# Mixture of 16 experts by group: one group over all tokens, the other three over gathered tokens

### What is the reference?

```python
def hier_moe(x, w_group, b_group, w_router, b_router, w_gate, w_up, w_down):
    probs_g = softmax(xf @ w_group + b_group)              # 4 groups
    p_top, g_idx = lax.top_k(probs_g, 1)                   # one group for each token
    logits_e = (xf @ w_router + b_router).reshape(T, 4, 4)
    in_group = take_along_axis(logits_e, g_idx)            # the 4 experts of that group
    w_top, e_local = lax.top_k(softmax(in_group), 2)       # two of them
    ...
    gates = ...                                            # [tokens, 16], zero for all others
    h = silu(einsum('td,edf->tef', xf, w_gate)) * einsum('td,edf->tef', xf, w_up)
    y = einsum('tef,efd->td', h * gates[:, :, None], w_down)
```

### What does the change do?

SP now loads the experts in an order that the routing gives: the groups are sorted by the number of their tokens, the largest first. Units of the stage are thus loaded only after the routing, by an index that SP reads into four registers (`value_load`). Experts 0 to 3 of this order are computed over all 256 tokens as before, with the gates of their group only. The other three groups can hold at most 128, 85 and 64 tokens; these are gathered: VectorE writes selection matrices SEL of zeros and ones (tokens by 277 slots), TensorE multiplies the normalised activations by them in float32, ScalarE scales the result (XGF), and both split it. In gate and up of these experts the gathered tokens are the stationary side and the weights the moving one (`gathered_cols`), the result is multiplied by a gate for each slot, turned back by TensorE (`hidden_turned`), split, and multiplied by down into PSUM banks 2 and 3 (`gathered_rows`). After the fourth expert of a group, its sum is split (`group_high`, `group_low`) and added to Y by products with the turned selection (`scatter`). The loops of the stage are written out in place of hardware loops. The order around the change, cut to its core; `hidden`, `silu`, `product`, `split` and `used` of ScalarE and VectorE do for a narrow group what they did before, on at most 256 columns and with `cap` partitions:

```diff
             def moe(layer):
-                def expert(w, k):
-                    def at(e):
-                        if isinstance(e, int):
-                            return w[layer, e].rearrange("(k p) n -> p k n", p=P)
-                        return w[layer, bass.ds(e, 1)].rearrange("e (k p) n -> p (e k) n", p=P)
-                    return at
-                ffn(expert(a["w_gate"], KC), expert(a["w_up"], KC), expert(a["w_down"], 2), EXPERTS, 0)
+                sp.wait_ge(s["gi_ready"], layer + 1)
+                first = [sp.value_load(GI[0:1, p:p+1], min_val=0, max_val=EXPERTS - 4) for p in range(4)]
+                def expert(w, c, k, cols):
+                    load(w[layer, bass.ds(first[c // 4] + c % 4, 1)].rearrange("e (k p) n -> p (e k) n", p=P), k, cols)
+                for c in range(EXPERTS + 1):
+                    if c < EXPERTS:
+                        expert(a["w_gate"], c, KC, UC)
+                        expert(a["w_up"], c, KC, UC)
+                    if c:
+                        expert(a["w_down"], c - 1, 2, D)
...
-        GB = ar(0, EXPERTS, S)
+        GB = ar(0, 4, S)
+        CAPS = [S, P, S // 3, S // 4]
+        OFFS = [None, 0, P, P + S // 3]
+        SLOTS = sum(CAPS[1:])
+        SEL = ar(2048, NT, SLOTS)
+        XGF = ar(3072, KC, SLOTS)
...
+            def gathered_cols(bank, p, mid=None):
+                slot = unit()
+                cap = CAPS[p]
+                xh, xl = gathered(0, p), gathered(1, p)
+                for k in range(KC):
+                    if mid is not None and k == KC // 2:
+                        mid()
+                    w = slice(k * UC, (k + 1) * UC)
+                    o = PB[0:cap, bank, 0:UC]
+                    pe.matmul(o, xh[:, k, :], HI[:, slot, w], start=k == 0, stop=False)
+                    pe.matmul(o, xh[:, k, :], LO[:, slot, w], start=False, stop=False)
+                    mm = pe.matmul(o, xl[:, k, :], HI[:, slot, w], start=False, stop=k == KC - 1)
+                mm.then_inc(s["w_used"], 1)
+            def gathered_rows(c):
+                slot = unit()
+                cap = CAPS[c // 4]
+                for k in range(2):
+                    for h in range(2):
+                        w = slice(k * D + h * 512, k * D + h * 512 + 512)
+                        mm = split_product(PB[0:cap, 2 + h, :], HH[:, k, 0:cap], HL[:, k, 0:cap],
+                                           HI[:, slot, w], LO[:, slot, w], c % 4 == 0 and k == 0, c % 4 == 3 and k == 1)
+                mm.then_inc(s["w_used"], 1)
+            def hidden_turned(c, p=None):
+                cap = CAPS[c // 4]
+                pe.wait_ge(s["h_mul"], n.next("hm"))
+                if p is not None:
+                    selection_turned(p)
+                for j in range(2):
+                    mm = pe.transpose(PB[:, 1, j * P:j * P + cap], HT[0:cap, j * P:(j + 1) * P], IDENT[0:cap, 0:cap])
+                mm.then_inc(s["ht_full"], 1)
...
+            def scatter(p):
+                cap = CAPS[p]
+                pe.wait_ge(s["yg_lo"], n.next("yg"))
+                pe.wait_ge(s["st_ready"], n.at("st") + p)
+                for t in range(NT):
+                    for h in range(2):
+                        w = slice(h * 512, (h + 1) * 512)
+                        for z in range(2):
+                            mm = pe.matmul(Y[:, t, w], SELT[p][0:cap, t * P:(t + 1) * P], YG[z][0:cap, w],
+                                           start=False, stop=p == 3 and z == 1)
+                    if p == 3:
+                        mm.then_inc(s["y_last" if t else "y_tile"], 1)
             def moe(layer):
                 pe.wait_ge(s["rw_in"], 16 * 4)
+                if layer == 0:
+                    pe.matmul(Y[:, 1, 0:P], ONES[:, :], TRIL[:, :], start=True, stop=True)
...
-                    mm = pe.matmul(Y[0:20, 0, 0:S], RWR[:, layer, k, :], TMP[k // 2][:, (k % 2) * S:(k % 2 + 1) * S],
-                                   start=k == 0, stop=k == KC - 1)
+                    for t in range(NT):
+                        mm = pe.matmul(Y[:, 0, t * 512:t * 512 + 20],
+                                       TMP[k // 2][:, (k % 2) * S + t * P:(k % 2) * S + (t + 1) * P], RWR[:, layer, k, :],
+                                       start=k == 0, stop=k == KC - 1)
                 mm.then_inc(s["rt_full"], 1)
+                pe.wait_ge(s["oh_ready"], layer + 1)
+                for t in range(NT):
+                    pe.matmul(Y[:, 0, 64:68], ONES[:, :], OH[:, t, :], start=t == 0, stop=t == 1)
...
+                for b in (2, 3):
+                    claim(b, counted=False)
+                pe.wait_ge(s["sel_ready"], layer + 1)
+                x0 = KC * layer
+                for k in range(KC):
+                    if k >= 2:
+                        pe.wait_ge(s["xg_f"], x0 + k - 1)
+                    for t in range(NT):
+                        mm = pe.matmul(PB[:, 2 + k % 2, 0:SLOTS], XN[:, t, k * P:(k + 1) * P], SEL[:, t, :],
+                                       start=t == 0, stop=t == 1)
+                    mm.then_inc(s["xg_full"], 1)
+                pe.wait_ge(s["gt_ready"], layer + 1)
+                for t in range(NT):
+                    mm = pe.transpose(Y[0:4, 1, t * P:(t + 1) * P], SM[:, 64 + t * 16:68 + t * 16], IDENT[:, :])
                 mm.then_inc(s["rt_full"], 1)
-                f = ffn(EXPERTS, 0)
-                next(f)
-                pe.wait_ge(s["gt_ready"], layer + 1)
...
+                pe.wait_ge(s["xg_f"], x0 + KC - 1)
+                for p in range(1, 4):
+                    for t in range(NT):
+                        mm = pe.matmul(PB[0:CAPS[p], 2, 4 * p:4 * p + 4], SEL[:, t, OFFS[p]:OFFS[p] + CAPS[p]], F1[:, t, :],
+                                       start=t == 0, stop=t == 1)
+                mm.then_inc(s["gw_full"], 1)
+                for c in range(EXPERTS + 1):
+                    if 0 < c <= 4:
+                        pe.wait_ge(s["h_mul"], n.next("hm"))
+                    if c < 4:
+                        claim(0)
+                        cols_T(0, new=c == 0)
+                        if c == 0:
+                            read(1)
+                        cols_T(1)
+                    elif c < EXPERTS:
+                        if c in (4, 8, 12):
+                            pe.wait_ge(s["xg_lo"], 3 * layer + c // 4)
+                        def mid():
+                            hidden_turned(c - 1, c - 4 if c < 8 else None)
+                        claim(0)
+                        gathered_cols(0, c // 4, mid if c > 4 else None)
+                        if c > 4:
+                            pe.wait_ge(s["h_lo"], n.next("h"))
+                            if c < 8:
+                                pe.wait_ge(s["st_ready"], n.at("st") + c - 4)
+                        gathered_cols(1, c // 4)
+                    else:
+                        hidden_turned(c - 1)
+                        pe.wait_ge(s["h_lo"], n.next("h"))
+                    if c == 9 or c == 13:
+                        scatter(c // 4 - 1)
...
+                    if 0 < c <= 4:
+                        pe.wait_ge(s["h_lo"], n.next("h"))
+                        rows(HH, HL, 0, c == 1, False)
+                    elif c > 4:
+                        if c == 5:
+                            pe.wait_ge(s["gw_sb"], layer + 1)
+                        gathered_rows(c - 1)
+                scatter(3)
...
+                def group_high(p):
+                    act.activation(YG[0][0:CAPS[p], :], PB[0:CAPS[p], 2:4, :].rearrange("p a b -> p (a b)"), ACT.Copy)\
+                        .then_inc(s["yg_hi"], 1)
                 act.wait_ge(s["r_dve"], n.next("rd"))
                 act.activation(SM[:, 128:136], SM[:, 128:136], ACT.Exp).then_inc(s["r_act"], 1)
+                gather_scaled((0, 1))
                 act.wait_ge(s["r_dve"], n.next("rd"))
                 act.activation(SM[:, 190:192], SM[:, 190:192], ACT.Exp).then_inc(s["r_act"], 1)
-                ffn(EXPERTS, 0, True)
+                split()
+                gather_scaled(range(2, KC))
+                table(SILU_SET)
+                split(2)
+                for c in range(EXPERTS):
+                    if c > 4:
+                        if c < 8:
+                            p = c - 4
+                            act.wait_ge(s["ht_full"], n.at("htf") + 1)
+                            act.activation(SELT[p][0:CAPS[p], :], PB[0:CAPS[p], 1, S:2 * S], ACT.Copy).then_inc(s["st_ready"], 1)
+                        hidden(c - 1)
+                    silu(c)
+                    if c == 1:
+                        hidden(0)
+                    used()
+                    split()
+                    if c:
+                        used()
+                        if 0 < c < 4:
+                            hidden(c)
+                        if c % 4 == 0 and c > 4:
+                            group_high(c // 4 - 1)
+                        if c < EXPERTS - 1:
```

(117 more changed lines are left out.)

142 lines of the change are left out of this document (100 added, 42 removed).

### What does the profiler show before the change?

One profiled execution on the slowest core, in us unless ns is written; L12 is line 12 of the kernel. 1 busy time (PEld: TensorE's weight loads), 2 busy tenths in 40 slices (PEclk: granted clock), 3 DMA queues, 4 the chain that ended last, 5 costly groups with the idle time before them and its releaser, 6 DMA issues.

```text
span 1934.2 us, 31040 instructions
## 1 busy us (share of the span) xinstructions
PE 1851.9 (96%) x12912; PEld 1722.8 (89%) x12912; DVE 1052.8 (54%) x1033; ACT 851.9 (44%) x885; POOL 90.6 (5%) x123
## 2 busy tenths in 40 slices
PE   6998899999999899999999998999999999989998
PEld 6996799999887799999899998799989998979997
DVE  4764655555755655555654556444455455655444
ACT  4554443433554443433534366433453435344343
POOL 7000011000300020000000000000000000000000
PEclk9999999999999999999999999999999999999999
DMA  7532556555431556555555534255546554645552
GB/s 223 175 132 87 174 165 205 191 178 195 154 130 44 175 176 215 187 182 173 167 187 189 172 117 147 78 186 193 181 144 197 187 182 138 211 131 196 177 192 87
DMA packets 236856, 320.12 MB, mean 166 GB/s; under 512 B 5537, under 2 KB 210704, under 8 KB 236528
## 3 DMA queue, kind: packets, MB, share of 16 engines
q1 hardware_dynamic: 234080, 309.09, 49.3%
q0 software_dynamic: 2704, 10.00, 1.7%
HBM read 317.98 MB, written 1.08 MB: 165 GB/s over the span
## 4 chain that ended last, share of the span: by engine, by line
PE 87%; DVE 5%; ACT 4%; DMA 2%; issue 1%; SPq 0%; DVEq 0%; ACTq 0%
PE PB L320 19%; PE PB L321 19%; PE PB L322 19%; PE Y L320 9%; PE Y L321 9%; PE Y L322 9%; ACT HI L802 1%; PE Y L543 1%; DVE LO L1232 1%; DMA gate_scratch<-SM 1%; DVE ST L1295 1%; PE PB L386 1%; DMA AR<-gate_scratch 1%; DVE XN L1292 0%; ACT XN L863 0%
## 5 line engine op out<-in xcount | busy, mean ns | idle before, releaser
L1232 DVE TENSOR_TENSOR LO<-RAW,HI 128x2048 fp32r<-128x2048 f32 (+1 forms) x297 | 676.1, 2280 | 529.0 <-ACT HI L802 528.9
L320 PE MATMUL PB<-XTH,HI 128*128 128x256 f32 x2896 | 823.8, 284 | 9.7 <-DVE XTL L1270 6.7
L321 PE MATMUL PB<-XTL,HI 128*128 128x256 f32 x2896 | 821.5, 284 | 0.0
L322 PE MATMUL PB<-XTH,LO 128*128 128x256 f32 x2896 | 821.3, 284 | 0.0
L802 ACT ACTIVATE HI<-RAW 128x2048 fp32r<-128x2048 f32 (+1 forms) x297 | 557.1, 1880 | 306.7 <-PE PB L322 257.2
L320 PEld LDWEIGHTS PB<-XTH,HI 128*128 128x128 f32 x2896 | 557.6, 193 | 15.5 <-DVE XTL L1270 7.9
L321 PEld LDWEIGHTS PB<-XTL,HI 128*128 128x128 f32 x2896 | 557.7, 193 | 2.5
L322 PEld LDWEIGHTS PB<-XTH,LO 128*128 128x128 f32 x2896 | 557.6, 193 | 0.0
L320 PE MATMUL Y<-HI,HH 128*128 128x512 f32 x560 | 221.5, 395 | 8.8 <-DVE HL L1241 8.8
L321 PE MATMUL Y<-LO,HH 128*128 128x512 f32 x560 | 220.7, 394 | 0.0
L322 PE MATMUL Y<-HI,HL 128*128 128x512 f32 x560 | 219.8, 392 | 0.0
(11 more groups left out here) (324 smaller groups left out, 1454.8 us busy)
## 6 DMA issues: line engine op xcount, KB each, us to landing
RAW<-in_w_gate SPq DMA_DIRECT2D x32, 1024.0 KB, 5.5
RAW<-in_w_up SPq DMA_DIRECT2D x32, 1024.0 KB, 5.5
RAW<-in_w_down SPq DMA_DIRECT2D x32, 1024.0 KB, 4.9
RAW<-in_ffn_pre_w_gate SPq DMA_DIRECT2D x22, 1024.0 KB, 5.3
RAW<-in_ffn_pre_w_up SPq DMA_DIRECT2D x22, 1024.0 KB, 5.3
RAW<-in_ffn_pre_w_down SPq DMA_DIRECT2D x22, 1024.0 KB, 5.0
RAW<-in_ffn_post_w_gate SPq DMA_DIRECT2D x22, 1024.0 KB, 5.3
RAW<-in_ffn_post_w_up SPq DMA_DIRECT2D x22, 1024.0 KB, 5.3
```

The lines of the kernel that those rows point to most:

```text
L320: pe.matmul(out_ap, ah, bh, start=start, stop=False)
L321: pe.matmul(out_ap, ah, bl, start=False, stop=False)
L322: return pe.matmul(out_ap, al, bh, start=False, stop=stop)
L1232: dve.tensor_tensor(LO[:, slot, 0:w], RAW[:, slot, 0:w], HI[:, slot, 0:w].bitcast(F32), ALU.subtract).then_inc(s["w_split"], 1)
```

### How fast was the old version?

| | us |
|---|---|
| median of 3 runs | 1938.82 |
| lowest and highest | 1933.32 and 1940.18 |
| the profiled execution, its own time | 1935.95 |
| its span, from first to last instruction | 1934.2 |
| TensorE busy | 1851.9 |
| VectorE busy | 1052.8 |
| ScalarE busy | 851.9 |
| mean granted clock of TensorE | 0.985 |

### Did it help?

The kernel now needs 4.6% less time.

| | before | after |
|---|---|---|
| median, us | 1937.17 (4 runs) | 1846.57 (4 runs, 1844.44 to 1853.43) |
| ratio, 95% interval | | 0.9538 [0.9523, 0.9552] |
| profiled execution, its span | 1935.95, 1934.2 | 1853.43, 1851.7 |
| TensorE, VectorE, ScalarE busy | 1851.9, 1052.8, 851.9 | 1709.7, 1043.3, 859.6 |
| mean granted clock | 0.985 | 0.968 |

The forecast was 1842 us, in a range of 1812 to 1885. The profiled execution is the slowest of its four (the others' spans are 1842.7 to 1845.8), so its 82.5 us of gain are fewer than the 90.6 between the medians.

The account below looks back on a forecast made before the run. TensorE was taken as the bound, busy 1851.9 of 1934.2 us. Each layer's stage loses 48 us, 96 in two: from 1936.0 to 1840, and with the median 2.9 higher 1842 us, range 1812 to 1885.

Parts of the forecast that it names:

- The turn: Gathered experts: the loop from one down product's end to the next, through copy, split, low half and up, takes 10.9 us.
- the sum: Layer 0's mixture stage, added piece by piece from first gate at 226.2 to tile 0's end at 434.4, against 482.4.
- The end: Close of a layer's mixture stage: last turning, low half, down, group sum and half a scatter, 8.2 us.
- The start: Before the first gate product: loads wait for routing, tokens are gathered; first gate 19.7 us later, bounds 13 and 30.
- the gates' way through memory: Gates go to memory and back, leaving TensorE idle 3.97 us before; forecast to begin at 225, so the hole goes.
- The clock: Gathered turns: TensorE waits 1.9 us once a turn, and the granted clock stays full.
- Rival (4): The clock falls in the gathered stage: up and down cost double, 16.5 us a turn, 1970 in total; 5%.
- My threshold between 2.03 and 3.26 us of wait: Gathered turns: the clock falls once TensorE's wait reaches some length between 2.03 and 3.26 us.
- Rival (1): Gathered turns: the weight buffer's loop decides, not the low-half wait; 9.8 us a turn, 24 us less, 1818; 13%.
- Rival (2): Gathered turns: loads are late; 11.5 to 12.1 us a turn, 13 to 26 us more, about 1868; 15%.
- Rival (3): The start is dearer: register reads of 4 us and more, gather at half clock; 8 us a layer, 1858; 10%.
- Rival (5): The change does not do what it says: narrow groups give no fewer products; 1%.

Follow-up runs that it names:

- experiment 2: Changed kernel with the low half of the hidden values ahead of the down split, for gathered experts; 1836.24 us, 0.9485 of the kernel before.
- experiment 4: Changed kernel with eight more products in front of gate in gathered turns; 1841.44 us, 0.9511 of the kernel before.
- experiment 5: Changed kernel with eight more products in front of up, behind the low-half wait, in gathered turns; 1875.11 us, 0.9682 of the kernel before.
- experiment 3: Changed kernel with experts loaded in fixed order, without waiting for the routing or reading registers; 1849.33 us, 0.9545 of the kernel before.
- Experiment 1: Changed kernel with GpSimd's normalisation arithmetic seven weight units earlier; 1843.00 us, 0.9515 of the kernel before.
- experiment 8: Changed kernel with the edits of Experiment 1 and experiment 2, plus group-sum splits behind the next hidden values; 1826.22 us, 0.9422 of the kernel before.

### Why was the prediction right?

The time, 1846.6 for 1842, and the mechanism of the turn hold; that the whole came so close owes something to errors that cancel. Step by step, layer 0 of the profile:

| | forecast | measured | late by |
|---|---|---|---|
| first gate product | 226.2 | 226.73 | 0.5 |
| first down (226.2 + 4 x 5.76) | 249.2 | 252.36 | 3.1 |
| up of expert 5 (299.8 + 10.9 - 5.6) | 305.1 | 310.45 | 5.3 |
| up of expert 6 (one turn and 0.7) | 316.7 | 324.32 | 7.6 |
| up of expert 15 (434.4 - 8.2 - 5.6) | 420.6 | 428.04 | 7.4 |
| end of tile 0 | 434.4 | 442.0 | 7.6 |

- *The turn*: 10.38 to 10.71 us for 10.9 where it is plain and at full clock. That it is this loop is shown by experiments 2, 4 and 5. The nine turns from up of expert 6 to up of 15, with sums, scatters and two half-clock spells, took 103.7 for 103.9; this match is partly luck, since plain turns were 0.2 to 0.5 us too short and the spells, not in the sum, added 3.
- *The end*: 14.0 us from the last up for 13.8.
- *The start*: the time was right, with compensating parts. The index was ready at 210.89, forecast 210.0; the four register reads took until 213.52, 2.6 us instead of 1.9; the load landed after 5.6 us, forecast 5.6. The Trainium skill ("DMA: Bandwidth & Descriptors", Latency and other measured facts) gives about 600 ns as the floor of a register load; the estimate from it for four, 2.4 us, is nearer to the 2.6 than my 1.9. The late loads hardly count, since the gather decides (experiment 3). The rows (the last scaling, forecast to end at 225.1, ends at 226.23):

```profile
210.72 0.17 DVE L1698 CAST GI<-SM 128x4 int32<-128x4 f32 x1
...
213.28 5.92 PE L597 MATMUL PB<-AR,XN 128*128 128x277 f32 x16 [3.84 <-DVE AR L1710]
...
213.52 0.40 SPq L167 DMA_DIRECT2D RAW<-in_w_gate  x1
...
219.16 1.91 ACT L941 ACTIVATE HI<-RAW 128x2048 fp32r<-128x2048 f32 x1 [1.13 <-DMA RAW<-in_w_gate]
...
225.65 0.58 ACT L1082 ACTIVATE AR<-PB,PV 128x277 f32<-128x277 f32 x1 [0.35 <-PE PB L597]
```

- *Not in the sum*, 2.6 us: between first gate and first down. I let the full experts run at 5.76 each. A wait of 0.78 us for the gated product and one of 1.32 for the low half of the hidden values stood among the first ones. The second is not the gates' way through memory any more (read back from 230.75 on, some 4.65 us as in the earlier trace rows): VectorE had the split at 247.82 to do before it multiplied by the gates at 250.03. The rest, 0.5 us, was not taken apart.
- *Not in the sum*, 4.5 us: GpSimd's arithmetic. The sum put this work at nothing without a reason: a wait on a count of used units moves with the stage, and I did not ask what its work would then stand beside. Experiment 1 gives it 2.4 us of wait and 2.6 of clock; that is 0.5 more than the 4.5, since without the collision the way from first down to up of expert 6 is 0.5 us shorter than forecast (67.0 for 67.5).
- *The clock*: "I keep full clock" was right for most turns. Rival (4), a fall in every turn, did not come, but a fall in some did. After the wait of 2.48 at 357.06 products are 0.213 us apart up to 360.50; 16 of them cost 1.5 us. My threshold between 2.03 and 3.26 us of wait was the wrong picture: the same 1.74 was harmless in one kernel and not in another, and the same 2.94 in one layer of experiment 4 and not in the other.
- *Rival (1)*: no, and its 9.8 was no floor. *Rival (2)*: no; TensorE waited for no load, at 302 GB/s in 340 to 350. Loads begin to hold up a turn when turns come down to 9.2 us (experiment 8). *Rival (3)*: no, 0.5 us. *Rival (5)*: no, 24 products each.

Two layers, each 48 us shorter in the forecast, make 96; 81.0 were there at the end of the second stage, 15 fewer. The profiled execution (1853.4) missed the 1840 forecast for it by 13: the 1.5 us the other way lie behind the second stage and were not taken apart.

What stays open is what exactly decides on the clock. Eight products more in front of gate shortened the waits before up by 0.7 to 1.0 us, and the turns kept 1.00 but for one spell in layer 1; the same eight behind the wait left the waits as long as they were, and layer 0 got two spells more. No run here isolates the cause.

### What carries over to other kernels?

When a stage shrinks, work out the loop through every engine that remains, in program order, rather than busy times: an operation in front of the one that TensorE waits for set this turn, and moving it gave 13 to 14 us. Then look at everything that hangs on counts or events of the stage, GpSimd's side work too, and ask what it will stand beside once TensorE no longer covers it. Where TensorE comes to wait about 2 us a turn, count some half-clock spells of 1.5 us each, and take changes of a few microseconds in such a loop as partly theirs: compare both layers before you explain such a change.

### What did the runs show of the hardware that I had not expected?

- VectorE's 2.29 us split took 4.03 to 4.50 us beside GpSimd's additions and products of 1024 columns, and these up to 4.46 instead of 2.42.
- The granted clock fell to half behind waits of 2.14 and 2.48 us, behind one of 1.74 in one kernel and not in another, and behind one of 2.94 in the second layer of a kernel and not in its first.
- Four register reads of SyncE from SBUF took 2.6 us, from the index written to the next DMA issue.
- With loads of 1 MB overlapping, 366 GB/s were delivered over 5 us (experiment 2, 355 to 360), and TensorE was busy throughout.
